# A fused short-convolution and spatial-gating block on eight cores: three of seven products in 512 columns, quarter sums of x within the spatial part, and y reloaded in 16 KB runs

**Profile.** The page is one execution under the profiler, slowest core; times in us unless marked ns, Lnnn a source line. Parts: engine busy times, 40 slices in busy tenths (PEclk is TensorE's granted clock), DMA queues, the critical chain, the costliest instruction groups (busy, mean ns, idle before and its releaser), DMA issues.

```text
span 4719.6 us, 61528 instructions; the slowest of 8 cores (4701.9 to 4719.6 us)
## 1 busy us (share of the span) xinstructions
PE 4627.4 (98%) x23202; PEld 2266.9 (48%) x23202; DVE 2678.8 (57%) x3527; ACT 713.2 (15%) x1220; POOL 282.8 (6%) x472
## 2 busy tenths in 40 slices
PE   8999899998999999999999999999999999999998
PEld 4444676774444444444444444444444444444443
DVE  6313565663333644444444444447777777888876
ACT  5211111010100222222222222210000000000004
POOL 1000000000000000000000000000000000000013
PEclk9999999999999999999999999999999999999999
DMA  9544345556888756666565656677767778898987
GB/s 229 101 90 85 73 88 92 95 93 167 173 174 177 146 119 135 129 130 135 122 133 124 132 125 129 128 162 155 165 161 163 174 183 194 216 207 219 213 194 276
DMA packets 277680, 708.47 MB, mean 150 GB/s; under 512 B 49424, under 2 KB 165136, under 8 KB 232848
## 3 DMA queue, kind: packets, MB, share of 16 engines
q0 software_dynamic: 62256, 399.01, 47.0%
q1 hardware_dynamic: 195328, 262.44, 18.2%
q10 hardware_dynamic: 19808, 43.09, 2.9%
HBM read 966.09 MB, written 119.54 MB: 230 GB/s over the span
## 4 chain that ended last, share of the span: by engine, by line
PE 93%; DMA 3%; DVE 2%; issue 1%; ACT 1%; SPq 0%; ACTq 0%; DVEq 0%
PE ps L642 82%; PE ps L755 7%; PE ps L751 4%; DMA TT<-h_d 1%; DVE AB L1235 1%; DMA AB<-y_d 1%; DVE TT L1235 1%; ACT TT L971 0%; ACT AB L1042 0%; DMA ws<-w_kq 0%; DMA hh_d<-TT 0%; DVE TT L1298 0%; DVE AB L1252 0%; DVE TT L1347 0%; SPq L335 0%
## 5 line engine op out<-in xcount | busy, mean ns | idle before, releaser
L1235 DVE TENSOR_TENSOR AB<-ps,AB 128x512 f32<-128x512 f32 x1385 | 924.9, 687 | 764.3 <-PE ps L642 761.9
L642 PE MATMUL ps<-AB,TT 128*128 128x512 bf16 x6096 | 1346.7, 379 | 4.8 <-DVE AB L1235 4.8
L642 PE MATMUL ps<-ws,AB 128*128 128x512 bf16 x4272 | 930.4, 380 | 28.0 <-DMA AB<-y_d 21.1
L642 PEld LDWEIGHTS ps<-AB,TT 128*128 128x128 bf16 x6096 | 596.8, 98 | 726.3 <-issue 9.2
L642 PE MATMUL ps<-AB,ws 128*128 128x512 bf16 x3872 | 859.2, 379 | 7.9 <-DVE AB L1252 3.3
L642 PEld LDWEIGHTS ps<-ws,AB 128*128 128x128 bf16 x4272 | 417.9, 98 | 535.4 <-issue 35.6
L642 PEld LDWEIGHTS ps<-AB,ws 128*128 128x128 bf16 x3872 | 376.7, 98 | 465.0 <-issue 11.9
L642 PE MATMUL ps<-AB 128*128 128x512 bf16 x1840 | 408.4, 380 | 8.1 <-DVE AB L1235 8.1
L1235 DVE TENSOR_TENSOR TT<-TT 128x512 f32<-128x512 f32 (+5 forms) x315 | 312.6, 999 | 115.6 <-ACT TT L971 100.1
L642 PEld LDWEIGHTS ps<-AB 128*128 128x128 bf16 x1840 | 179.9, 98 | 228.0 <-issue 13.5
L1235 DVE TENSOR_TENSOR TT<-ws 128x2048 bf16<-128x2048 bf16 x204 | 244.9, 1218 | 52.7 <-DMA ws<-w_cv 47.0
(11 more groups left out here) (126 smaller groups left out, 2463.6 us busy)
## 6 DMA issues: line engine op xcount, KB each, us to landing
ws<-w_up POOLq DMA_DIRECT2D x88, 1024.0 KB, 10.4
AB<-w_d POOLq DMA_DIRECT2D x80, 768.0 KB, 11.8
a_d<-AB SPq DMA_DIRECT2D x118, 448.0 KB, 4.3
ws<-w_cv POOLq DMA_DIRECT2D x48, 1024.0 KB, 10.3
TT<-w_up POOLq DMA_DIRECT2D x40, 1024.0 KB, 10.1
ws<-w_out POOLq DMA_DIRECT2D x32, 1024.0 KB, 15.0
TT<-w_d POOLq DMA_DIRECT2D x40, 768.0 KB, 18.4
ws<-w_d POOLq DMA_DIRECT2D x40, 768.0 KB, 22.7
```

What stands on the lines that cost most here:

```text
L642: m = e.matmul(bank[:, lo:lo + n], lhsT=l, rhs=r, start=first and i == 0, stop=last and i == len(pairs) - 1, skip_group_check=more)
L1235: return e.tensor_tensor(out=o, in0=a, in1=b, op=op)
```

**Old kernel.**

| what | before |
| --- | --- |
| median of 3 timed runs (lowest, highest) | 4921.19 us (4724.38, 5468.45) |
| the profiled execution's own time | 4721.16 us |
| its span, slowest core (all cores) | 4719.6 us (4701.9 to 4719.6) |
| PE busy | 4627.4 us, 98% |
| VectorE busy | 2678.8 us, 57% |
| idle of PE before the first out-projection matmul | 21.1 us |
| chain that ended last | PE 93%, DMA 3%, DVE 2% |

**Computes.**

```python
xn = rmsnorm(h, mix_norm_g[l])
proj = jnp.einsum('bsd,de->bse', xn, w_in[l])          # (B, S, IN_PROJ_WIDTH)
b_gate, c_gate, h_in, u, v = jnp.split(proj, split_points, axis=-1)
y_a = short_conv_mixer(b_gate, c_gate, h_in, conv_w[l])  # B * causal_dwconv3(C * h_in), 2048 wide
y_b = chunked_spatial_gating(jax.nn.gelu(u), jax.nn.gelu(v),
                             spatial_w[l], spatial_b[l])  # u * (W_s v + b), chunks of 128
y = jnp.concatenate([rmsnorm(y_a, conv_out_norm_g[l]),
                     rmsnorm(y_b, gmlp_out_norm_g[l])], axis=-1)
h = h + jnp.einsum('bse,ed->bsd', y, w_out[l])           # out-projection, 4096 x 4096
xn = rmsnorm(h, mlp_norm_g[l])
a = jnp.square(jax.nn.relu(jnp.einsum('bsd,df->bsf', xn, w_up[l])))
h = h + jnp.einsum('bsf,fd->bsd', a, w_down[l])
return rmsnorm(h, final_norm_g)                          # D_MODEL 4096, D_FF 16384
```

**Modification.**

- Products 6, 5 and 3 (banks E and A) of the 16 steps that used two matmuls of 257 columns now use one of 512 columns a slice. What was copied or added out of those banks in two parts is now one instruction. Products 1, 7, 2 and 4 keep 257.
- The quarter sums G1, G6 and G7 are made during heads 4 to 7 of the spatial part, not after head 11. The sums for products 3 and 4 both come after head 15, 3 before 4; PE waits for those of 4 just before product 4.
- `y_d` is laid out so that eight chunks of one partition are 16 KB in a row, and the reload reads such runs. Chunks 25 to 29 are loaded before step 23's first product has ended, chunk 24 last.
- The first eight out-projection tiles run in two rounds of 8 K-slices; the first round needs only the first 2 MB of y. The sum for y_a's norm moves behind them.

```diff
-    y_d = nc.dram_tensor("y_d", [32, 128, TOK], BF16).ap()
+    y_d = nc.dram_tensor("y_d", [4, 128, 8 * TOK], BF16).ap()
...
+        y_dt = lambda c, k=1: y_d[c // 8][:, (c % 8) * TOK:(c % 8 + k) * TOK]
...
+        short = lambda q, s: q % 3 == 2 or s in "AE"
...
-                    e.dma_start(out=y_d[hd][:, h * 512:(h + 1) * 512], in_=yb[h]).then_inc(*yb_st[h].on(hd))
+                    e.dma_start(out=y_dt(hd)[:, h * 512:(h + 1) * 512], in_=yb[h]).then_inc(*yb_st[h].on(hd))
...
-                    e.dma_start(out=y_d[16 + 2 * jp + f], in_=ys[jp % 2][f]).then_inc(*ya_st[f].on(jp))
+                    e.dma_start(out=y_dt(16 + 2 * jp + f), in_=ys[jp % 2][f]).then_inc(*ya_st[f].on(jp))
...
             def y_load(n, c, p, k):
-                e.dma_start(out=yT[:, p:p + k, :], in_=y_d[c:c + k].rearrange("c p t -> p c t")).then_inc(*y_in[n].on(0))
+                e.dma_start(out=view(AB, p * 2048, k * TOK, BF16), in_=y_dt(c, k)).then_inc(*y_in[n].on(0))
 
             for f in range(2):
                 e.wait_ge(*ya_st[f].at(6))
+            y_load(3, 25, 9, 5)
             e.wait_ge(*pe_in.at("m", 23, 1))
             y_load(0, 0, 0, 8)
-            y_load(3, 24, 8, 6)
             e.wait_ge(*pe_in.at("m", 23, 6))
             y_load(1, 8, 16, 8)
             e.wait_ge(*pe_in.at("m", 23, 7))
             y_load(2, 16, 24, 8)
+            y_load(4, 24, 8, 1)
...
-                    if q % 3 == 2:
+                    if short(q, s):
...
                     e.wait_ge(*dve_in.at("tb", 14, 1))
-                    e.wait_ge(*dve_in.at("gs", 4, 3))
...
                 cv_mul(q, 3, "A", False, True)
                 pe_in.also("tile", CV0 + 2 * q)
+                if q == 0:
+                    e.wait_ge(*dve_in.at("gs", 4, 3))
                 e.wait_ge(*dve_in.at("cb", q))
                 cv_mul(q, 4, "B", False, True)
...
+                    if db == 0 and half == 1:
+                        row = [None] * NT
+                        for z in range(2):
+                            e.wait_ge(*y_in[z].at(0))
+                            for t in range(NT):
+                                if z == 0:
+                                    row[t] = fresh(("o", 0, 1, t), dve_out, "o", 0, 1, t)
+                                m = mul(row[t], 0, 512, [(y_at(1, z * 8 + cc)[:, t * 128:(t + 1) * 128],
+                                                          ss[z][:, cc * 512:(cc + 1) * 512]) for cc in range(8)],
+                                        z == 0, z == 1)
+                                if z == 1:
+                                    m.then_inc(*pe_out.on("o", 0, 1, t))
+                        pe_out.also("tile", i)
+                        pe_out.also("tile", i + 1)
+                        i += 2
+                        continue
                     if db == 0:
-                        for n in ((0, 1) if half else (2, 3)):
+                        e.wait_ge(*dve_in.at("sqa", 7, 1))
+                        sums_by_token("ssa", dve_out, "ssa").then_inc(*pe_out.on("ssa"))
+                        for n in (2, 3, 4):
                             e.wait_ge(*y_in[n].at(0))
-                        if half == 0:
-                            e.wait_ge(*act_in.at("ya", 7, 1))
+                        e.wait_ge(*act_in.at("ya", 7, 1))
                     for t in range(NT):
                         bank = fresh(("o", db, half, t), dve_out, "o", db, half, t)
                         mul(bank, 0, 512, [(y_at(half, cc)[:, t * 128:(t + 1) * 128],
@@ -852,9 +876,6 @@
                         if t == NT - 1:
                             pe_out.also("tile", i)
                             pe_out.also("tile", i + 1)
-                        if db == 0 and half == 1 and t == 2:
-                            e.wait_ge(*dve_in.at("sqa", 7, 1))
-                            sums_by_token("ssa", dve_out, "ssa").then_inc(*pe_out.on("ssa"))
...
-                if q % 3 == 2:
-                    copy(k5c[:, r], pst[CB["A"]]).then_inc(*act_in.on("k5", q))
-                else:
-                    copy(k5c[:, 2:257], pst[CB["A"]][:, 2:257])
-                    copy(k5c[:, 257:HW], pst[CB["A"] + 1][:, 0:257]).then_inc(*act_in.on("k5", q))
+                copy(k5c[:, 2:HW], pst[CB["A"]]).then_inc(*act_in.on("k5", q))
...
+                    if g == 2:
+                        for n in (1, 6, 7):
+                            x_quarters(n, hd - 8)
...
-            for n in (1, 6, 7):
-                for r in range(4):
-                    x_quarters(n, r)
...
-            for hd in (12, 13):
+            for hd in range(12, 16):
                 spatial(hd)
-            for r in range(4):
-                x_quarters(4, r)
-            for hd in (14, 15):
-                spatial(hd)
-            for r in range(4):
-                x_quarters(3, r)
+            for n in (3, 4):
+                for r in range(4):
+                    x_quarters(n, r)
             add(inv2, inv_bc, inv_bc, ALU.mult).then_inc(*dve_in.on("inv2"))
...
-                add(T(k22), P("E"), T(k1c)).then_inc(*dve_in.on("ca", q))
+                add(k22[:, 2:HW], pst[CB["E"]], k1c[:, 2:HW]).then_inc(*dve_in.on("ca", q))
...
-                if b:
-                    result(q, "12", 0, 512, None, pst[CB["A"]]).then_inc(*dve_in.on("o12", q))
-                else:
-                    result(q, "12", 0, 255, None, pst[CB["A"]][:, 2:257])
-                    result(q, "12", 255, 512, None, pst[CB["A"] + 1][:, 0:257]).then_inc(*dve_in.on("o12", q))
+                result(q, "12", 512, pst[CB["A"]]).then_inc(*dve_in.on("o12", q))
                 e.wait_ge(*dve_in.at("cc", q))
-                add(T(k22), P("A"), T(k22)).then_inc(*dve_in.on("oA", q))
+                add(k22[:, 2:HW], pst[CB["A"]], k22[:, 2:HW]).then_inc(*dve_in.on("oA", q))
...
-                        if db == 0 and half == 1 and t == 2:
+                        if db == 0 and half == 0 and t == 0:
                             square8(tmp8, inv8, inv8, dve_out, "i8")
                             e.wait_ge(*pe_out.at("ssa"))
```

More of the change, by code:

```diff
@@ L263, in build @@
         ya_st = [dma("ya_st%d" % i) for i in range(2)]
-        y_in = [dma("y_in%d" % i) for i in range(4)]
+        y_in = [dma("y_in%d" % i) for i in range(5)]
         hh_st = [dma("hh_st%d" % i) for i in range(2)]
@@ L1321, in x_quarters @@
                                4: (XTv[:, s, 1, 0:HW], XTv[:, s, 1, 0:HW], XTv[:, s, 0, 0:HW], ALU.subtract)}[n]
-                if n in (1, 6, 7):
+                if n in (1, 7):
                     e.tensor_copy(out=o_edge(n)[:, s], in_=XTv[:, s, int(n == 7), 0:2])
@@ L1366, in recip, with result @@
                 e.reciprocal(out=v, in_=v).then_inc(*s.on(name))
-            for hd in (12, 13):
+            for hd in range(12, 16):
                 spatial(hd)
-            for r in range(4):
-                x_quarters(4, r)
-            for hd in (14, 15):
-                spatial(hd)
-            for r in range(4):
-                x_quarters(3, r)
+            for n in (3, 4):
+                for r in range(4):
+                    x_quarters(n, r)
             add(inv2, inv_bc, inv_bc, ALU.mult).then_inc(*dve_in.on("inv2"))
-            def result(q, s, lo, hi, o, src):
+            def result(q, s, n, src):
                 f, c = {"11": (0, 0), "12": (0, HW), "21": (1, 0), "22": (1, HW)}[s]
@@ L1384, in result @@
                     return add(d, src, d, ALU.mult)
-                d = cS[f][:, c + lo:c + hi]
-                by = inv2[:, c + lo:c + hi] if kind == 0 else d
+                d = cS[f][:, c:c + n]
+                by = inv2[:, c:c + n] if kind == 0 else d
                 if len(src.shape) == 3:
@@ L1430, in vector_engine @@
                 e.wait_ge(*dve_in.at("cb", q))
-                add(T(k22), T(k22), T(kq), ALU.subtract).then_inc(*dve_in.on("cc", q))
+                add(k22[:, 2:HW], k22[:, 2:HW], kq[:, 2:HW], ALU.subtract).then_inc(*dve_in.on("cc", q))
                 add(T(k11), P("C"), T(kq), ALU.subtract).then_inc(*dve_in.on("cd", q))
@@ L1442, in vector_engine @@
                     e.wait_ge(*dve_in.at("inv2"))
-                if b:
-                    result(q, "12", 0, 512, None, pst[CB["A"]]).then_inc(*dve_in.on("o12", q))
-                else:
-                    result(q, "12", 0, 255, None, pst[CB["A"]][:, 2:257])
-                    result(q, "12", 255, 512, None, pst[CB["A"] + 1][:, 0:257]).then_inc(*dve_in.on("o12", q))
+                result(q, "12", 512, pst[CB["A"]]).then_inc(*dve_in.on("o12", q))
                 e.wait_ge(*dve_in.at("cc", q))
-                add(T(k22), P("A"), T(k22)).then_inc(*dve_in.on("oA", q))
+                add(k22[:, 2:HW], pst[CB["A"]], k22[:, 2:HW]).then_inc(*dve_in.on("oA", q))
                 e.wait_ge(*dve_in.at("oA", q))
-                result(q, "22", 0, 512, None, k22[:, 2:HW]).then_inc(*dve_in.on("o22", q))
+                result(q, "22", 512, k22[:, 2:HW]).then_inc(*dve_in.on("o22", q))
```

(4 more changed lines are left out.)

**Estimate beforehand.** TensorE was taken to bound the convolution steps, with the large gain at the handover. 5.3 + 23.5 - 3 + 0.5 = 26 us from 4721 us gave about 4695 us, stated cautiously as 4697 us, range 4684 to 4716 us.

**After the run.** The kernel needs nearly the same time, 0.42% less.

The changed kernel takes 4707.96 us in the median of 8 runs (4700.94 to 5373.62), the kernel before 4725.99 us in the same series (4723.89 to 5468.45). The ratio is 0.9958 with a 95% interval of 0.9944 to 0.9973: 0.42% faster, about 20 us.

What follows compares the result with a forecast made beforehand.

Steps and rivals of the forecast that it cites:

- The columns: In the 16 convolution steps, 48 products using 512 columns instead of two 257-column matmuls save 0.11 us each, 5.3 us.
- The wait for y: Between convolution steps and out-projection, TensorE's 21.06 us idle until y is back goes; matmuls cover the second 2 MB.
- The new wait for x: After the first eight out-projection tiles, VectorE can't empty a bank until x lands near 1130 us; costs 3 us.
- The slow matmuls: At the out-projection's start, 48 matmuls take 12.86 us where 10.4 would do; the 2.5 us loss goes with the idle time.
- The moved quarter sums: In the first convolution step, reordered sums give almost nothing, 0.5 us; VectorE works without pause up to product 4's add.
- The way to a slower kernel: At the handover, y's long runs crowd out out-projection weights; TensorE waits for these, then some 15 us for x: about 4730 us.

**Why the prediction was right, and where a term was off.**

The main cause of the measured 0.42% is that TensorE no longer stands still between the convolution steps and the out-projection while y is read back. That wait was 20.1 us in the mean of the cores; it is gone, and 5.3 us of waiting for x stands in its place, which leaves 14.7 of the 19.2 us by which the mean span fell. With the wider matmuls of the convolution steps alone, and nothing changed at the handover, the wait was whole (mean 20.0 us) and the kernel gained 0.16%, with an interval that touches zero. With the handover alone TensorE never waited for y on the four cores that can be read. The wait went because y was back sooner: its second 2 MB took 22.1 us from issue to landing on the slowest core in place of 38.0.

1. **The columns, 5.3 us: right.** The prediction had 48 products of the convolution steps save this by using one matmul of 512 columns a slice in place of two of 257. It came from 7.13 us for two products of 257 columns against 6.91 us for two of 512, 48 times 0.11 us. The steps became 4.8 us shorter in the mean of the cores (629.7 to 624.9 us), and by as much when only the columns were changed (624.6 us). The Trainium skill, "TensorE: Matmul & The Clock Gate", section "Wait — 56ns, not 53.3ns?", gives a matmul N cycles of 2.4 GHz plus about 2.5 ns; by it two matmuls of 257 columns against one of 512 would cost 3.3 ns more, an estimate. The trace has 222.8 ns (7.13 us over 32 pairs) against 216 ns (6.91 us over 32), so 6.9 ns before rounding, twice that, and the measurement decides.

2. **The wait for y, 21 us gone: right in size, but the reason named was not needed.** The prediction leaned on two rounds: the first eight out-projection tiles need only the first 2 MB of y at first, and 14 us of matmuls cover the second. Alone they would have left some 7 us of the wait, an estimate from the kernel before, where the first 2 MB was back at 1101.9 us and the second at 1125.7 us; the prediction gave no price for what was to bring the second sooner, so that the whole term came true is partly luck. With one round in place of two TensorE stood for a mean of 2.0 us ahead of the first tile and 2.1 us behind the eighth, 4.1 us in place of 5.3, and the mean span was the same (4693.9 and 4693.4 us). What brought y back in time were the order of its loads and the length of their contiguous runs in DRAM, and neither alone: with one round, the new order and 2 KB runs the idle time ahead of the first tile was 10.6 us in the mean, with the old order and 16 KB runs 12.0 us, with both 2.0 us. The order takes 1.25 MB out of the busy stretch and 1.5 MB from between the two loads that the first tiles need. The long runs give y a larger share against the weights: on the slowest core y moved 5.21 MB in 28 us in packets of 15 KB in place of 4.29 MB in packets of 2.0 KB, while the weights' queue fell from 2.30 to 1.95 MB and its loads took 20.5 us, not 14.8. With the order the same and only the runs longer, y's share of the engines went from a mean of 53.4% to 61.6%, and the loads of the weights from 15.0 to 19.1 us. The Trainium skill, "DMA: Bandwidth & Descriptors", section "Queues, rings and completion order", says that each DMA engine takes the queues in turn, a packet at a time; the trace agrees in direction, as the queue whose packets grew won time and the other lost it, though far less than in proportion to the packets (47.8% to 56.7% of the engines' time on the slowest core, for packets seven times as long).

3. **The new wait for x, 3 us: right in kind, too small.** VectorE can't empty the banks of the first eight tiles before the residual x is there, so TensorE was to stand for 3 us behind them. It was 5.3 us in the mean and 7.9 us on the slowest core. The prediction let x land near 1130 us, since it is asked for sooner and has less traffic ahead; on the slowest core it was asked for at 1107.3 us (1112.8 before) and VectorE's adds began at 1134.0 us (1139.6 before), so it gained the 5.5 us of the earlier request and nothing more. Part of the reason is the second 2 MB of x: it was asked for at 1128.6 us before and at 1114.7 us after, and so it shares the way with the first for longer. With it held back until the first had landed TensorE's wait fell from 5.3 to 2.1 us on the four cores compared.

4. **The slow matmuls, 2.5 us gone: this step failed.** Behind the wait for y the first 48 matmuls ran below the full clock, and the prediction took that loss as saved together with the wait. It came back behind the new wait for x, a larger one. Granted clock on the slowest core, first the kernel before right behind its wait for y, then the changed kernel (columns: stretch, its length, busy time and count of PE, PEld, DVE, ACT, POOL, then the granted clock, DMA share, GB/s):

```profile
1126.00:1129.00 3.00, 3.00 (x8) 1.04 (x9) 0.00 (x0) 0.00 (x0) 0.00 (x0) 0.50 0.94 321
1129.00:1135.00 6.00, 6.00 (x26) 2.51 (x25) 0.00 (x0) 0.00 (x0) 0.00 (x0) 0.86 1.02 337
...
1099.20:1127.00 27.80, 27.78 (x129) 12.43 (x127) 4.44 (x5) 4.09 (x4) 0.53 (x1) 1.00 1.01 253
1127.00:1134.80 7.80, 0.00 (x0) 0.00 (x0) 0.84 (x2) 0.00 (x0) 1.05 (x2) 0.85 0.98 191
1134.80:1138.30 3.50, 3.44 (x17) 3.47 (x18) 3.50 (x6) 0.00 (x0) 0.00 (x0) 0.50 1.01 211
1138.30:1143.00 4.70, 4.70 (x13) 1.68 (x14) 1.63 (x6) 0.21 (x1) 0.00 (x0) 0.54 1.04 202
1143.00:1150.00 7.00, 7.00 (x34) 3.23 (x33) 1.50 (x2) 1.44 (x4) 0.00 (x0) 1.00 0.84 185
```

   In the changed kernel the clock is full for the eight tiles, falls to 0.50 (1.2 GHz) in the wait and stays there for 3.5 us and most of the next 4.7. The 16 small matmuls of the norm's sum take 3.55 us, which took 1.84 us before, and the 45 matmuls behind them 12.02 us where 9.7 us would do at 216 ns: 4.0 us lost, where the kernel before lost 2.5 us and the prediction counted on none.

5. **The moved quarter sums, 0.5 us in the first convolution step: right that it is nearly nothing.** VectorE's row of adds ahead of the step's product 4 is as long in the new order as in the old; the add came 0.72 us later on a core that began its steps 0.72 us later. TensorE was merely idle at another place: 4.3 us before product 4, where VectorE had not finished. With the sums left where they were and only the columns changed, the steps were no longer (624.6 against 624.9 us).

The sum of 26 us became about 20 us, by 2.3 us more of waiting for x and 4.0 us of slow matmuls, and the time of 4707.96 us lies 11 us above the 4697 us, inside 4684 to 4716. The way to a slower kernel that the prediction named, long runs of y crowding out the loads of the out-projection weights, was half real: these loads did become slower (14.8 to 20.5 us), but they had been asked for early enough that TensorE never waited for them at the handover.

**What to carry to other kernels.**

A wait at a seam between two stages is worth its full length only if the next wait behind it is far off: list what lands next (here x, for which TensorE then stood 5.3 us) and subtract it and the slow clock that follows it (4.0 us on the slowest core). Order the transfers by first use and keep what isn't needed yet out of the way, and then ask whether the arithmetic must still be reordered to need less data at first: with the new order and longer runs the wait was nearly gone without the two rounds. What the two rounds do alone was not run. Longer runs are paid for by the other queue, so look at the slack of what it loads.

**What the runs showed of the hardware that was not expected.**

- Longer runs won y's queue a share from the other queue more than they made its bytes cheaper. In the mean of the eight cores, over 28 us and per MB, y took 11.3 points of the engines' time before and 10.9 after the change; with the old order of the loads 11.2 points with 2 KB runs and 11.4 with 16 KB runs; but with the new order 12.1 and 10.7.
- SyncE issued the four loads of y in 18.31 us with runs of 2 KB and in 7.81 us with runs of 16 KB, most of the latter spent waiting for TensorE's products. A single issue took up to 8.5 us with short runs and 0.5 us with long ones on the slowest cores of the two kernels. Over all cores it was up to 10.5 and 1.3 us, and up to 20.9 us with short runs in the new order.
- Cores of one execution differed by 16 us in the wait for y with short runs in the new order (2.1 and 18.4 us), though all ran the same program. In each pair of neighbouring cores one waited 9.0 us or less and the other 16.0 us or more.
